# Attention scores with 64-row rotary products, dealt out in pairs of blocks

**Trace summary.** How to read it: one execution, slowest core, us unless ns; L and a number is a source line. 1 busy time by engine, 2 the same in 40 slices (tenths; PEclk the granted TensorE clock), 3 DMA queues, 4 the chain that set the end, 5 groups by cost and what they waited for, 6 DMA issues and landing times.

```text
span 3323.2 us, 48512 instructions
## 1 busy us (share of the span) xinstructions
PE 3091.8 (93%) x17652; PEld 2611.1 (79%) x17652; DVE 1373.4 (41%) x2428; ACT 1158.3 (35%) x2089; POOL 655.4 (20%) x597
## 2 busy tenths in 40 slices
PE   4899999766899999999996999989999999999999
PEld 4668888656778888888786888868888888877887
DVE  5377777533567676775324111112222222222111
ACT  3552245433245555554225111123332333222110
POOL 2111211064212121221221000012121221112221
PEclk8999999887899999999998999999999999999999
DMA  6233354572411121211553111122121212135321
GB/s 216 77 118 99 111 165 157 202 232 63 116 36 57 45 60 42 63 51 59 170 165 127 70 73 73 47 79 76 57 76 57 76 57 76 57 109 170 101 89 62
DMA packets 261517, 318.50 MB, mean 96 GB/s; under 512 B 16851, under 2 KB 195283, under 8 KB 257908
## 3 DMA queue, kind: packets, MB, share of 16 engines
q1 hardware_dynamic: 261398, 316.89, 29.2%
HBM read 214.07 MB, written 102.76 MB: 95 GB/s over the span
## 4 chain that ended last, share of the span: by engine, by line
PE 83%; DVE 4%; POOL 3%; issue 3%; DMA 3%; ACT 3%; SPq 1%; POOLq 0%; DVEq 0%; ACTq 0%
PE PS L325 11%; PE PS L326 11%; PE PS L327 11%; PE PS L2117 4%; PE PS L2118 4%; PE PS L2119 4%; PE PS L2222 4%; PE PS L2224 3%; PE PS L2223 3%; PE PS L1578 3%; PE PS L1600 2%; PE PS L1601 2%; PE PS L1602 2%; PE PS L1567 2%; PE PS L2360 2%
## 5 line engine op out<-in xcount | busy, mean ns | idle before, releaser
L325 PE MATMUL PS<-hTh,whi 128*128 128x512 f32 x1664 | 660.9, 397 | 28.1 <-DVE hTl L281 14.5
L326 PE MATMUL PS<-hTl,whi 128*128 128x512 f32 x1664 | 652.0, 392 | 0.0
L327 PE MATMUL PS<-hTh,wlo 128*128 128x512 f32 x1664 | 651.9, 392 | 0.0
L325 PEld LDWEIGHTS PS<-hTh,whi 128*128 128x128 f32 x1664 | 315.2, 189 | 102.5 <-issue 18.1
L327 PEld LDWEIGHTS PS<-hTh,wlo 128*128 128x128 f32 x1664 | 315.1, 189 | 66.9
L326 PEld LDWEIGHTS PS<-hTl,whi 128*128 128x128 f32 x1664 | 315.5, 190 | 63.2
L317 POOL TENSOR_TENSOR whi<-wraw,zero 128x1024 fp32r<-128x1024 f32 x52 | 99.9, 1922 | 981.1 <-PE PS L327 953.0
L2117 PE MATMUL PS<-ow_h,of_h 128*128 128x512 f32 x576 | 225.0, 391 | 7.6 <-DVE oy L2074 7.6
L2118 PE MATMUL PS<-ow_l,of_h 128*128 128x512 f32 x576 | 224.8, 390 | 0.0
L2119 PE MATMUL PS<-ow_h,of_l 128*128 128x512 f32 x576 | 224.7, 390 | 0.0
L1676 ACT ACTIVATE pth<-PS 128x512 fp32r<-128x512 f32 x256 | 153.6, 600 | 187.5 <-PE PS L1578 187.5
(11 more groups left out here) (251 smaller groups left out, 6018.1 us busy)
## 6 DMA issues: line engine op xcount, KB each, us to landing
projT<-pev SPq DMA_DIRECT2D x80, 256.0 KB, 2.6
xt<-x SPq DMA_DIRECT2D x8, 2048.0 KB, 9.0
mw<-wmod SPq DMA_DIRECT2D x64, 256.0 KB, 2.8
oxt<-x SPq DMA_DIRECT2D x32, 512.0 KB, 4.8
sg_v<-vev SPq DMA_DIRECT2D x64, 256.0 KB, 2.3
wraw<-wuz SPq DMA_DIRECT2D x32, 512.0 KB, 5.9
vm<-sg_v SPq DMA_DIRECT2D x16, 1024.0 KB, 5.6
sgT<-mT SPq DMA_DIRECT2D x16, 1024.0 KB, 4.4
```

The source lines that it names most:

```text
L325: pe.matmul(PS[:, bank, :], w[1][:, s, k, :], hTh[:, k, b], start=(k == 0), stop=False)
L326: pe.matmul(PS[:, bank, :], w[1][:, s, k, :], hTl[:, k, b], start=False, stop=False)
L327: mm = pe.matmul(PS[:, bank, :], w[2][:, s, k, :], hTh[:, k, b], start=False, stop=(k == KD - 1))
```

**Old kernel.**

| what | us |
| --- | --- |
| median of three runs (3323.81 to 3331.67) | 3331.22 |
| profiled execution, its own time | 3325.03 |
| its span | 3323.2 |
| TensorE busy in the span | 3091.8 (93%) |
| VectorE / ScalarE / GpSimd busy | 1373.4 / 1158.3 / 655.4 |
| first to last score product | 912.9 to 1551.3 |

**Computes.**

```
s = einsum('bqhd,bkhd->bhqk', qn_i, kn) + einsum('bqhr,bkr->bhqk', qr_i, kr)   # d = 128, r = 64 (rotary, shared by heads)
p = softmax(s)
o = einsum('bhqk,bkhd->bqhd', p, v)
```

**Modification.** The rotary query operand gets a fourth slot: slot 3 has the high part in both halves of the rows, slot 2 the high part above the low part as before; GpSimd makes it with one more copy. The product with `krl` now uses slot 3 and 64 rows only: rows 0 to 63 for the even block of a pair, rows 64 to 127 for the odd one, issued one after the other at the head of the pair. The product low by low is no longer computed. Score blocks are issued two at a time, once both their banks have been read; the two turns follow. VectorE's maxima and low parts are reordered in the same manner. The operand moves to another address.

```diff
--- before.py
+++ after.py
@@ -1201,7 +1201,7 @@
         pth = at("pth", M0 + 127 * K, [P, NT, 2 * P], F32R)
         ptl = at("ptl", M0 + 143 * K, [P, NT, 2 * P], F32R)
         qraw = at("qraw", M0 + 163 * K, [P, 2, 2, P])
-        qsl = at("qsl", M0 + 165 * K, [P, 2, 3, P], F32R)
+        qsl = at("qsl", M0 + 64 * K, [P, 2, 4, P], F32R)
         diag = at("diag", M0 + 168 * K, [P, 2, P])
         mzt = at("mzt", M0 + 169 * K, [P, 2 * P])
         ost = at("ost", M0 + 170 * K, [P, 2 * P])
@@ -1560,15 +1560,18 @@
 
 
                 kh, kl = kvh[h % 2][:, 0, :], kvl[h % 2][:, 0, :]
-                pe.wait_ge(s_q, N * 3 + 9)
+                pe.wait_ge(s_q, N * 4 + 12)
                 for b in banks:
-                    pe.wait_ge(s_exp, N * 4 + b + 1)
                     o, c = PS[:, b, :], blk(b)
-                    pe.matmul(o, qsl[:, u, 0, :], kh[:, c], start=True, stop=False)
+                    if b % 2 == 0:
+                        pe.wait_ge(s_exp, N * 4 + b + 2)
+                        for e in range(2):
+                            r = slice(ROPE * e, ROPE * e + ROPE)
+                            pe.matmul(PS[:, b + e, :], qsl[r, u, 3, :], krl[r, blk(b + e)], start=True, stop=False)
+                    pe.matmul(o, qsl[:, u, 0, :], kh[:, c], start=False, stop=False)
                     pe.matmul(o, qsl[:, u, 0, :], kl[:, c], start=False, stop=False)
                     pe.matmul(o, qsl[:, u, 1, :], kh[:, c], start=False, stop=False)
-                    pe.matmul(o, qsl[:, u, 2, :], krh[:, c], start=False, stop=False)
-                    pe.matmul(o, qsl[:, u, 2, :], krl[:, c], start=False, stop=True).then_inc(s_S, 1)
+                    pe.matmul(o, qsl[:, u, 2, :], krh[:, c], start=False, stop=True).then_inc(s_S, 1)
 
             def turn(N, u, c):
 
@@ -1624,15 +1627,14 @@
                     def values_if(c):
                         if before:
                             values(hb, I - 1, c)
-                    for b in range(2):
-                        scores(h, N, u, (b,))
-                        turn_if(b)
+                    scores(h, N, u, (0, 1))
+                    turn_if(0)
+                    turn_if(1)
                     piece(0)
-                    scores(h, N, u, (2,))
+                    scores(h, N, u, (2, 3))
                     if u == 0:
                         turn_if(2)
                     piece(1)
-                    scores(h, N, u, (3,))
                     if u == 0:
                         turn_if(3)
                         values_if(0)
@@ -1768,20 +1770,19 @@
                         if not (first and u == 0):
                             los(N - 1, 1 - u, c)
                     maximum(N, u, 0)
+                    maximum(N, u, 1)
                     lo(0)
-                    maximum(N, u, 1)
                     lo(1)
                     piece(0)
                     maximum(N, u, 2)
+                    maximum(N, u, 3)
                     if u == 0:
                         lo(2)
                         piece(1)
-                        maximum(N, u, 3)
                         lo(3)
                         piece(2)
                     else:
                         piece(1)
-                        maximum(N, u, 3)
                         if not first:
                             shared(I - 1)
                         lo(2)
@@ -1808,14 +1809,17 @@
 
                 pool.wait_ge(s_qi[u], I * 16 + 16)
                 pool.wait_ge(s_S, N * 4 + 4)
-                pool.tensor_tensor(qsl[:, u, 0:3:2, :], qraw[:, u, :, :],
+                pool.tensor_tensor(qsl[:, u, 0:4:3, :], qraw[:, u, :, :],
                                    zero[:, 0:1].unsqueeze(1).broadcast_to([P, 2, P]), ALU.add).then_inc(s_q, 1)
-                pool.wait_ge(s_q, N * 3 + 7)
+                pool.wait_ge(s_q, N * 4 + 9)
+                pool.tensor_tensor(qsl[0:ROPE, u, 2, :], qraw[0:ROPE, u, 1, :],
+                                   zero[0:ROPE, 0:1].broadcast_to([ROPE, P]), ALU.add).then_inc(s_q, 1)
+                pool.wait_ge(s_q, N * 4 + 10)
                 pool.tensor_tensor(qsl[:, u, 1, :], qraw[:, u, 0, :], qsl[:, u, 0, :].bitcast(F32), ALU.subtract).then_inc(s_q, 1)
-                pool.wait_ge(s_q, N * 3 + 8)
-                pool.tensor_tensor(qsl[ROPE:P, u, 2, :], qraw[ROPE:P, u, 1, :], qsl[ROPE:P, u, 2, :].bitcast(F32), ALU.subtract
+                pool.wait_ge(s_q, N * 4 + 11)
+                pool.tensor_tensor(qsl[ROPE:P, u, 2, :], qraw[ROPE:P, u, 1, :], qsl[ROPE:P, u, 3, :].bitcast(F32), ALU.subtract
                                    ).then_inc(s_q, 1)
-                pool.wait_ge(s_q, N * 3 + 9)
+                pool.wait_ge(s_q, N * 4 + 12)
 
             def diagonal(N, I, u):
                 pool.wait_ge(s_rinv, N * 2 + 2)
@@ -1836,7 +1840,7 @@
             sp.wait_ge(s_qr, 128 * NB)
 
             def query(N, u):
-                sp.wait_ge(s_q, N * 3 + 3)
+                sp.wait_ge(s_q, N * 4 + 4)
                 sp.dma_start(qraw[:, u, :, :], q_all[ds(N, 1), :, :, :].rearrange("a p w q -> (a p) w q")).then_inc(s_qi[u], 16)
 
             def gates(h, i, I):
@@ -2249,7 +2253,7 @@
         s_uv, E_uv = s_kl, 8 * MH
         s_uvn, E_uvn = s_qi[0], 16 * NT * MH // 2
         s_uu, E_uu = s_qi[1], 16 * NT * MH // 2
-        s_uz, E_uz = s_q, 6 + 3 * NT * MH
+        s_uz, E_uz = s_q, 8 + 4 * NT * MH
         s_um, E_um = s_S, 8 + 4 * NT * MH
         s_ub, E_ub = s_nm, 6 * NT * MH
         s_ume, E_ume = s_exp, 4 + 4 * NT * MH
@@ -2403,7 +2407,7 @@
             main_pool(pool)
 
             latents_pool(pool)
-            pool.sem_inc(s_q, 6)
+            pool.sem_inc(s_q, 8)
             pool.sem_inc(s_dg, 2)
             attn_pool(pool)
```

**Forecast.** TensorE's product list was taken to bound the kernel: per query block 0.46 us plus 0.13 saved, 0.18 lost, net 0.41, times 64 about 26 us (38 without the changes); 30 taken, so 3301 us, 8 in 10 between 3287 and 3322.

**Effect.** The edit cost 0.66% of the run time.

The changed kernel takes 3350.31 us (median of four runs, 3346.67 to 3352.09) against 3329.12 us for the kernel before on the same chips: 1.0066 times as long, 95% interval 1.0051 to 1.0081, or 21.2 us more.

A forecast was written before the change was run, and what follows sets the result against it.

The forecast's parts named there:

- TensorE sets the pace and no new wait for another engine appears: Attention, 1000 to 1500 us: TensorE, busy 496.82 of 500 us, decides by its own products, provided no new wait appears.
- A pair on two row halves costs one product: Score products: two 64-row products on different row halves run at once; two products saved per query block, 0.46 us.
- A change behind each pair costs 0.09 us: TensorE, behind each pair of 64-row products: an allowance of 0.09 us, 0.18 us per query block.
- Putting turns (of four transposes each) in twos saves 0.13 us per query block: TensorE's turns: three changes from transposes to other products fall away over two query blocks, 0.13 us saved per block.
- The rival forecast: Pair in series, turns waiting for VectorE 0.2 us per query block: 13 us lost, 3344 us; slower by over 0.3%: 0.05.

**Why the prediction was wrong.**

The main cause: each change from 128-row to 64-row products and back costs TensorE about 0.4 us, more than the 0.23 us that a pair saves. With only the two 64-row products of a pair made full again, all else left as changed, the kernel took 3328.6 us, against 3327.19 us for the kernel before on the same chip and 3350.31 us for the changed one. With each 64-row product put at the head of its own block of scores, so that there are 256 such changes in place of 128, it took 3433.82 us.

Point by point:

- *TensorE sets the pace and no new wait for another engine appears.* Held. With the full rows back in the new order the time was that of before (ratio 1.0003, 0.9993 to 1.0013), so the later turns, the wait for two banks and the fourth GpSimd copy together cost nothing that can be measured.
- *A pair on two row halves costs one product.* Held for the pair alone. With both products of a pair forced onto the same half, the kernel took 30.6 us more than the changed one, 0.24 us for each of its 128 pairs, which is about one product. The Trainium skill, "TensorE: Matmul & The Clock Gate", section "The mechanism", has it that products on different row groups overlap; this trace agrees, with both products of a pair starting together, and with each pair issued twice the second one cost 0.23 us.
- *A change behind each pair costs 0.09 us.* This is the step that failed. It was sized by what follows transposes, and that was no change of row form; a change going into the pair was not counted at all. Measured by start distances: about 0.1 us going in and 0.3 us coming out, 0.39 to 0.40 us per pair, over four times the allowance; with two pairs per query block that is 0.60 us more than allowed, 38 us over the 64 query blocks. At both ends the weight load starts together with its product after an idle stretch of 0.17 to 0.25 us, where between full products it starts 0.23 us ahead. The Trainium skill, "TensorEngine Tiling (Array Packing)", section "Key Properties", states that changing the tiling mode, and not just the tile, drains TensorE. The start distances fit that, with 0.4 us there and back for 512-column products, but no run told a drain from a weight load that could not be hidden. The kernel before held the same marks, where its linear attention goes over to 64-row products and back: the weight loads stand idle ahead of the first 64-row product, and the full product behind the last one starts at 438.12 us and lasts 0.50 us, its neighbour 0.33 us after it, as behind the pairs. Those rows alone did not give the price: behind transposes the figures are much the same, 0.48 and 0.32 us.

```profile
437.03 0.67 PEld L638 LDWEIGHTS PS<-xa 64*64 64x64 f32 x40 [0.17 <-issue]
438.45 0.39 PE L326 MATMUL PS<-hTl,whi 128*128 128x512 f32 x1
438.68 0.40 PE L327 MATMUL PS<-hTh,wlo 128*128 128x512 f32 x1
```

- *Putting turns (of four transposes each) in twos saves 0.13 us per query block.* Failed as well. Eight transposes in a row took 0.87 us, twice the 0.44 us of four; the new order alone saved nothing, and the 8 us put down to it were missing.
- *The rival forecast*, a pair in series with new waits on VectorE, named the right side for the wrong reason: neither part of it occurred, and its 3344 us came near the measured 3350.31 us by luck.

The sum with the measured terms: for each of the 64 query blocks, with two pairs each, 2 x 0.23 us saved, 2 x 0.39 us added, net 0.32 us lost; 64 times, 20.5 us. Measured: 21.2 us.

**What to carry to other kernels.**

Half-row products run two at once, but a switch of row form has to be paid for. Here one switch there and back cost 0.4 us and a pair of 512-column products returned 0.23 us, so, as an estimate from these two numbers that no run tried, two pairs issued one behind the other between switches would just about break even and three would gain. Gather such products into long runs before counting on their overlap, and take the price of a switch from rows that contain that very switch.

A busy share does not show this loss, since products are recorded as busy while the next cannot start. Look at the distance from start to start, and for weight loads that start together with their product after an idle stretch that no other engine ended.

**What the runs showed of the hardware.**

- A change from 128-row to 64-row float32r products and back costs about 0.4 us for 512 columns (start-to-start distances of 0.33, 0.42 and 0.34 us in place of 0.23, with a single 64-row product between full ones).
- Two products of 64 rows on different halves start together, and a second pair behind the first costs 0.23 us; on the same half the second product alone costs 0.23 us (0.67 us to the next full product in place of 0.44).
- Float32 transposes of 128 columns took 0.11 us each, four or eight in a row (0.44 and 0.87 us). The first product behind them starts about 0.09 us before that time is up (0.35 and 0.79 us), and the next one makes up for it.
